# An early turn of the residual between the stages of an eight-core encoder step

## The chip, the cores and the metric

The kernel runs on all 8 cores of one Trainium2 chip, one program for all. The cores do not talk to each other: cores 0 to 3 each produce one tile of 128 frames of the prompt, cores 4 to 7 two running streams each. The metric is the device time in microseconds of the slowest core, as the median of several runs. A profile of one execution comes with it, taken on every core.

## The reference

A tile of 128 tokens with 1024 features goes through two layers. Each is half an FFN, a mixer, and half an FFN again, each between two RMS norms:

```python
def macaron_half(x, g_pre, g_post, w_in, w_out):
    return x + FFN_RES_SCALE * rms_norm(swiglu(rms_norm(x, g_pre), w_in, w_out), g_post)
...
        xp = macaron_half(xp, ng[0], ng[1], ffn_w_in[layer, 0], ffn_w_out[layer, 0])
...
        xp = xp + rms_norm(mp, ng[3])
        xp = macaron_half(xp, ng[4], ng[5], ffn_w_in[layer, 1], ffn_w_out[layer, 1])
```

The mixer of the first layer is forgetting attention beside an RWKV-7 recurrence, whose output `y` is normalised per head, scaled (`rw_ln_g`, `rw_ln_b`), added to a bonus and multiplied by a gate; the mixer of the second layer is a chunked gMLP. Everything is f32.

## The kernel before

**Precision.** Every large product is made of three fp32r products: each operand is split into a high part (ScalarE, Copy, L407 for weights) and a low part (VectorE, a subtraction, L412), and `three` (L436) adds hi*hi, hi*lo and lo*hi in PSUM.

**Weights.** They come as 161 panels of 1 MB (128x2048), in the order of use, issued by SP (L393) into 2 and, from ffn1 on, 6 raw slots. Panel i is split into slot i of 4 pairs `hi`/`lo`; its split waits until PE is done with panel i-4, and a raw slot comes free when its low part is done. `upto(i)` in the code of ScalarE and VectorE splits all panels up to i, so where it stands sets the order of the splits among the other work. A panel is 12 matmuls of 512 columns.

**Stages.** ffn0 (33 panels) and even_in (13) work on four tiles; even_out (4), ffn1 (33), ffn2 (33), gm_in (8), gm_out (4) and ffn3 (33) on the own tile alone. In an FFN, 22 panels make 11 blocks of gate and up columns, 11 panels are the output matrix; ScalarE's Silu for block j stands behind `upto(p0 + 2j + 3)`, so the third and fourth panel are split ahead of the first Silu.

**Between stages** (`act_between`, `dve_between`, `pe_turn_halves`; o numbers the five transitions). The output lies in two PSUM banks. ScalarE squares half 0, splits the two first panels of the next stage, squares half 1 (L538), takes the root (L545); VectorE inverts it, multiplies each half by `g_post` (L561), adds it to x (L576), multiplies x by the next `g_pre` (L583); PE transposes it (L592); ScalarE and VectorE split it into `m_hi`, `m_lo` (L600, L604). The root mean square of the new x itself (L473, L475) is only needed as a row scale later, in the Silu. The gains are loaded by SP (`sp_gain`, L454), 512 KB each.

**Mixer's end.** The recurrence runs in four chunks of 128 tokens, each engine in the order of the tables `RW_DVE`, `RW_ACT`, `RW_PE`, `RW_POOL`. After the last one (`YA1`) the head norm of y runs over ScalarE, PE (`mean`, `var`: products with a 128x128 matrix of heads) and VectorE on all 512 columns at once. PE does two of the four panels of even_out, on the attention half, meanwhile; the other two need y. SP issues four panels, the two state stores and then the gains on one queue.

**gMLP.** v is normalised, multiplied by `ws_t`, gated with u, transposed, split; then gm_out.

**Tables.** ScalarE's function tables are loaded automatically, just in front of the function that needs another set.

## Time and profile before

| | us |
|---|---|
| time, median of 3 runs | 1142.01 (1140.85 to 1144.05) |
| span of the profiled execution, slowest core (core 1) | 1147.9 |
| spans of the eight cores | 1125.6 to 1147.9 |
| PE busy | 1045.6 (91%) |
| VectorE busy | 601.3 (52%) |
| ScalarE busy | 513.1 (45%) |

Busy time is that of core 1. PE is busy nearly throughout; "busy" says nothing on its clock, and the 9% without work are mostly waits at the joints between stages. The profiled execution is one of its own, 5.9 us above the median of the timed runs. A row of the timeline gives start and duration in us, engine, line, what is written and read, and in brackets the idle time before it and what ended it.

### The profile page before, as it was taken

What the parts mean: (1) busy time and instruction counts of PE and PEld (TensorE: products, weight loads), DVE (VectorE), ACT (ScalarE), POOL (GpSimd) and SP (SyncE); (2) the same over time, 40 slices, a digit from 0 to 9 for tenths busy, and PEclk for the clock granted to TensorE, in tenths of its full rate; (3) what the DMA queues carried; (4) which work ended last, traced back from release to release, by engine and by line L of the source; (5) the groups of instructions that cost most, each with busy time, mean ns of one, the idle gap of its engine ahead of it and who ended that gap; (6) DMA issues with size and microseconds to landing.
All of it is one profiled execution on the core that took longest, in us unless ns stands there. A gap on an engine that the chain in (4) does not pass through costs nothing. (4 is left out here: it accounts for less than half of the span.)

```text
span 1147.9 us, 17053 instructions; the slowest of 8 cores (1125.6 to 1147.9 us)
## 1 busy us (share of the span) xinstructions
PE 1045.6 (91%) x7386; PEld 839.5 (73%) x7386; DVE 601.3 (52%) x644; ACT 513.1 (45%) x587; POOL 54.9 (5%) x78
## 2 busy tenths in 40 slices
PE   3999999999999789999989898689998998868996
PEld 2888888888888677788766676478876876656875
DVE  5232333323212636445454534378876887767985
ACT  5222322321212535442444323466656766747764
POOL 0000000000000000301304030000000000000000
PEclk8999999999999889999998989778887999888999
DMA  8223223223232422212241002879997999947993
GB/s 246 78 80 129 91 93 110 79 105 110 74 110 74 132 97 74 75 47 103 76 131 39 2 17 98 246 274 316 338 313 246 328 336 344 319 165 266 319 344 138
DMA packets 29739, 188.27 MB, mean 164 GB/s; under 512 B 4304, under 2 KB 5088, under 8 KB 8544
## 3 DMA queue, kind: packets, MB, share of 16 engines
q1 hardware_dynamic: 29664, 187.17, 48.8%
q8 instruction: 59, 0.97, 0.4%
q14 instruction: 16, 0.13, 0.0%
HBM read 185.30 MB, written 1.86 MB: 163 GB/s over the span
## 5 line engine op out<-in xcount | busy, mean ns | idle before, releaser
L412 DVE TENSOR_TENSOR w_lo<-raw,w_hi 128x2048 fp32r<-128x2048 f32 x87 | 199.0, 2293 | 154.2 <-ACT w_hi L407 154.2
L407 ACT ACTIVATE w_hi<-raw 128x2048 fp32r<-128x2048 f32 x87 | 165.7, 1912 | 217.3 <-PE ps L436 207.2
L436 PE MATMUL ps<-act_hi,w_hi 128*128 128x512 f32 (+2 forms) x528 | 201.4, 381 | 8.9 <-DVE act_lo L509 8.9
L436 PE MATMUL ps<-act_lo,w_hi 128*128 128x512 f32 (+2 forms) x528 | 198.7, 376 | 0.0
L436 PE MATMUL ps<-act_hi,w_lo 128*128 128x512 f32 (+2 forms) x528 | 198.5, 376 | 0.0
L412 DVE TENSOR_TENSOR w_lo<-act_memory,w_hi 128x2048 fp32r<-128x2048 f32 x74 | 167.4, 2288 | 33.6 <-ACT w_hi L407 33.6
L407 ACT ACTIVATE w_hi<-act_memory 128x2048 fp32r<-128x2048 f32 x74 | 139.4, 1911 | 12.0 <-DMA act_memory<-in_panels 10.2
L436 PE MATMUL ps<-w_hi,m_hi 128*128 128x512 f32 x312 | 134.6, 431 | 6.0 <-DVE w_lo L412 3.6
L436 PE MATMUL ps<-w_lo,m_hi 128*128 128x512 f32 x312 | 130.7, 419 | 0.0
L436 PE MATMUL ps<-w_hi,m_lo 128*128 128x512 f32 x312 | 130.4, 418 | 0.0
L436 PEld LDWEIGHTS ps<-act_hi,w_hi 128*128 128x128 f32 x528 | 100.3, 190 | 29.0 <-issue 7.5
L436 PEld LDWEIGHTS ps<-act_lo,w_hi 128*128 128x128 f32 x528 | 100.4, 190 | 18.3 <-issue 0.7
L436 PEld LDWEIGHTS ps<-act_hi,w_lo 128*128 128x128 f32 x528 | 100.3, 190 | 18.3
L694 DVE TENSOR_TENSOR silu_hid<-silu_hid,ps 128x512 f32<-128x512 f32 x22 | 15.1, 688 | 125.4 <-PE ps L436 125.4
L436 PEld LDWEIGHTS ps<-w_hi,m_hi 128*128 128x128 f32 x312 | 64.7, 208 | 21.1 <-DVE w_lo L412 5.1
L436 PEld LDWEIGHTS ps<-w_hi,m_lo 128*128 128x128 f32 x312 | 64.1, 205 | 14.6
L436 PEld LDWEIGHTS ps<-w_lo,m_hi 128*128 128x128 f32 x312 | 64.5, 207 | 12.8
L436 PE MATMUL ps<-w_hi,hid_lo 128*128 128x512 f32 x176 | 69.6, 396 | 0.0
L436 PE MATMUL ps<-w_lo,hid_hi 128*128 128x512 f32 x176 | 69.6, 395 | 0.0
L436 PE MATMUL ps<-w_hi,hid_hi 128*128 128x512 f32 x176 | 69.6, 395 | 0.0
L436 PE MATMUL ps<-w_hi,ht_hi 128*128 128x512 f32 x132 | 55.9, 423 | 7.4 <-DVE w_lo L412 7.3
L436 PE MATMUL ps<-w_hi,ht_lo 128*128 128x512 f32 x132 | 54.4, 412 | 0.0
(313 smaller groups left out, 1264.1 us busy)
## 6 DMA issues: line engine op xcount, KB each, us to landing
raw<-in_panels SPq DMA_DIRECT2D x87, 1024.0 KB, 5.3
act_memory<-in_panels SPq DMA_DIRECT2D x74, 1024.0 KB, 10.6
g_pre<-in_norm_g SPq DMA_DIRECT2D x6, 512.0 KB, 10.1
g_post<-in_norm_g SPq DMA_DIRECT2D x6, 512.0 KB, 12.9
x<-in_x SPq DMA_DIRECT2D x4, 512.0 KB, 9.2
k_cache<-in_k_cache SPq DMA_DIRECT2D x2, 1024.0 KB, 4.9
v_cache<-in_v_cache SPq DMA_DIRECT2D x2, 1024.0 KB, 7.4
consts<-in_consts SPq DMA_DIRECT2D x1, 928.0 KB, 5.3
```

The costliest lines, as they stand in the source:

```text
L407: act.activation(hi[slot][:, :], raw_slots[raw_slot(i)], ACT.Copy).then_inc(s_hi, 1)
L412: dve.tensor_tensor(lo[slot][:, :], raw_slots[raw_slot(i)], hi[slot][:, :].bitcast(F32), ALU.subtract).then_inc(s_lo, 1)
L436: mm = pe.matmul(out, left[a], right[b], start=(first and n == 0), stop=(last and n == 2))
L694: dve.tensor_tensor(hid[:, j % 2, :], silu[:, j % 2, :], ps[:, j % 2 * 4 + 2, :], ALU.mult).then_inc(s_hid, 1)
```

## The change

**Between stages.** Before, the whole chain behind the last matmul was serial: residual, times gain, transpose. Now x, still without the new branch, is multiplied by the next `g_pre` beforehand (`dve_next_gains`, two VectorE operations of 128x1024, the second for `g_post * g_pre`), and turned by plain f32 matmuls with the identity into banks 6 and 7 (`pe_turn_x`) ahead of a late panel of the stage: the last but one of ffn1 and ffn2, the last of even_out and gm_out. The branch is multiplied by the product of gains (`dve_products`) and turned by matmuls whose right side is the identity times the inverse root of each row (`dve_scales`), which add to the same banks. The residual in x is still formed, one half before and one behind the low parts. Seven dummy matmuls stand ahead of the turning. The first panel of a stage does its products with the high part first (`low_last`). ScalarE's tables are loaded by hand (`table`).

**Mixer's end** in halves of 256 columns; scale, shift and bonus are folded into the gate by POOL beforehand.

ScalarE at the transition from gm_out to ffn3, before: L538 squares half 1, L545 is the root, L473 squares the new x, L407 splits panels, L2015 is the first Silu.

```order
L538 ACTIVATE junk,stat<-ps 128x512
L545 ACT_TABLE_LOAD
L545 ACTIVATE stat<-stat 128x1
L600 ACTIVATE m_hi<-ps 128x512 x2
L473 ACTIVATE junk,stat<-x 128x1024
L475 ACTIVATE stat<-stat,eps 128x1
L407 ACTIVATE w_hi<-act_memory 128x2048 x2
L2015 ACT_TABLE_LOAD
L2015 ACTIVATE sil<-ps,stat 128x256
```

The same place now (L564, L571, L499, L419 and L2147 are the same operations):

```order
L564 ACTIVATE junk,stat<-ps 128x512
L571 ACTIVATE stat<-stat 128x1
L657 ACTIVATE m_hi<-ps 128x512 x2
L499 ACTIVATE junk,stat<-x 128x1024
L501 ACTIVATE stat<-stat,eps 128x1
L404 ACT_TABLE_LOAD
L419 ACTIVATE w_hi<-act_memory 128x2048 x2
L2147 ACTIVATE sil<-ps,stat 128x256
```

The load in front of the root is gone, and that of the Silu stands ahead of the two splits instead of behind them.

VectorE near the end of ffn1, before (L412 the low parts of panels, L2027 those of hidden columns, L561 output times gain):

```order
L412 TENSOR_TENSOR w_lo<-act_memory,w_hi 128x2048
L2027 TENSOR_TENSOR ht_lo<-ps,ht_hi 128x256
L412 TENSOR_TENSOR w_lo<-act_memory,w_hi 128x2048 x3
L549 TENSOR_SCALAR stat<-stat 128x1
L561 TENSOR_TENSOR yg<-ps,g_post 128x512
```

And now (L424 and L2160 are these low parts):

```order
L424 TENSOR_TENSOR w_lo<-act_memory,w_hi 128x2048
L2160 TENSOR_TENSOR ht_lo<-ps,ht_hi 128x256
L610 TENSOR_TENSOR xn<-x,g_pre 128x1024
L614 TENSOR_TENSOR xn<-g_post,g_pre 128x1024
L424 TENSOR_TENSOR w_lo<-act_memory,w_hi 128x2048 x3
L575 TENSOR_SCALAR stat<-stat 128x1
L622 TENSOR_TENSOR yp<-ps,xn 128x512
```

The two products with the gains stand between the last hidden low part and the splits of panels 26 to 28 of the stage.

PE at the end of even_out, now (y the mixer's output, xn x times gain, yp the branch times both gains); before, the eight operations on xn stood behind the last panel as transposes:

```order
L461 MATMUL ps<-w_hi,y_lo 128x512 x4
L635 MATMUL ps<-ident,xn 128x128 x8
L448 MATMUL ps<-w_hi,y_hi 128x512
...
L466 MATMUL ps<-ident 128x128 x7
L648 MATMUL ps<-scales,yp 128x128 x8
L458 MATMUL ps<-w_hi,m_hi 128x512
```

The turning of x came to stand ahead of the stage's last panel; dummies and the turning of the branch are behind it.

```diff
+    SQRT, SILU, GELU, TANH_EXP, LN_EXP = ("sqrt_and_others", "silu_and_others", "gelu_and_others", "exp_and_others",
+                                          "natural_log_exp_and_others")
+    tables = [None]
+
+    def table(act, name):
+        if tables[0] != name:
+            act.preload_act_table_set(name)
+        tables[0] = name
+
+    def low_last(pe, out, left, right, first, last, low_ready):
+
+        for b in range(4):
+            for n in range(2):
+                pe.matmul(out, left(b)[0], right(b)[n], start=(first and b == n == 0), stop=False)
+        low_ready(pe)
+        for b in range(4):
+            mm = pe.matmul(out, left(b)[1], right(b)[0], start=False, stop=(last and b == 3))
+        return mm
+
+    def pe_keep_warm(pe, n):
+        for _ in range(n):
+            pe.matmul(ps[:, 3, 0:P], ident[:, :], ident[:, :], start=True, stop=True)
...
-            sp.wait_ge(s_xg, 2 * (n - 2))
+            sp.wait_ge(s_gains, n - 2)
...
-    def dve_next_half(dve, o, half):
-        cols = slice(512 * half, 512 * half + 512)
-        dve.wait_ge(s_xup, TT + o + 1) if half else dve.wait_ge(s_xh, o + 1)
+    def dve_next_gains(dve, o):
         dve.wait_ge(s_gpre, 16 * (pre_tile(8 + o)[1] + 1))
-        dve.tensor_tensor(xn[:, o % 2, cols], x[:, OWN, cols], g_pre[:, cols], ALU.mult).then_inc(s_xg, 1)
+        if o:
+            dve.wait_ge(s_xup, TT + o)
+            dve.wait_ge(s_xgt, o)
+        dve.tensor_tensor(xn[:, 0, :], x[:, OWN, :], g_pre[:, :], ALU.mult).then_inc(s_xg, 1)
+        dve.wait_ge(s_gpost, 16 * (post_of(TT + o)[4] + 1))
+        if o:
+            dve.wait_ge(s_yp, 2 * o)
+        dve.tensor_tensor(xn[:, 1, :], g_post[:, :], g_pre[:, :], ALU.mult).then_inc(s_gains, 1)
+
+    def dve_products(dve, o, half):
+        i, cols = TT + o, slice(512 * half, 512 * half + 512)
+        dve.wait_ge(s_psq, psq_count(i, half))
+        dve.wait_ge(s_gains, o + 1)
+        if o:
+            dve.wait_ge(s_btr, 2 * o)
+        dve.tensor_tensor(yp[:, cols], ps[:, post_of(i)[2][half], :], xn[:, 1, cols], ALU.mult).then_inc(s_yp, 1)
+
+    def dve_scales(dve, o):
+        dve.wait_ge(s_prc, TT + o + 1)
+        if o:
+            dve.wait_ge(s_btr, 2 * o)
+        dve.tensor_scalar(scales[:, :], ident[:, :], stat[:, 7, TT + o:TT + o + 1], None, ALU.mult).then_inc(s_dg, 1)
+
+    def pe_turn_x(pe, o):
+        pe.wait_ge(s_xg, o + 1)
+        if o:
+            pe.wait_ge(s_blo, 2 * o)
+        for k in range(KD):
+            mm = pe.matmul(ps[:, 6 + k // 4, k % 4 * P:k % 4 * P + P], xn[:, 0, k * P:k * P + P], ident[:, :],
+                           start=(k % 4 == 0), stop=False, skip_group_check=True)
+        mm.then_inc(s_xgt, 1)
 
     def pe_turn_halves(pe, o):
+        pe_keep_warm(pe, 6)
+        pe.wait_ge(s_psq, psq_count(TT + o, 1))
+        pe_keep_warm(pe, 1)
+        pe.wait_ge(s_dg, o + 1)
         for half in range(2):
-            pe.wait_ge(s_xg, 2 * o + half + 1)
-            if o:
-                pe.wait_ge(s_blo, 2 * o)
+            pe.wait_ge(s_yp, 2 * o + half + 1)
             for k in range(4):
                 at = 512 * half + k * P
-                mm = pe.transpose(ps[:, 6 + half, k * P:(k + 1) * P], xn[:, o % 2, at:at + P], ident[:, :])
+                mm = pe.matmul(ps[:, 6 + half, k * P:(k + 1) * P], yp[:, at:at + P], scales[:, :],
+                               start=False, stop=True, skip_group_check=True)
             mm.then_inc(s_btr, 1)
...
+        table(act, SQRT)
         upto(31)
...
+        pe_mean(pe, step, 0)
         pe_YA(pe, OWN, step, 1)
-        pe.wait_ge(s_rwa, A["yt1", OWN])
-        step(pe.matmul(ps[:, 3, :], two_heads, y_t, start=True, stop=True), "mean", OWN)
+        pe_var(pe, step, 0)
+        pe_mean(pe, step, 1)
         pe.wait_ge(s_rwd, V["sadd1", OWN])
         pe.wait_ge(s_mlo, 1)
-        pe_mixer_out(pe, "even_out", mixed, ((0, 0, 0),))
-        pe.wait_ge(s_rwa, A["y_sq", OWN])
-        step(pe.matmul(ps[:, 1, :], two_heads, t7, start=True, stop=True), "var", OWN)
+        pe_mixer_out(pe, "even_out", mixed, ((0, 0, 0),), range(2))
+        pe_var(pe, step, 1)
+        pe_mixer_out(pe, "even_out", mixed, ((0, 0, 0),), range(2, 4))
         pe_mixer_out(pe, "even_out", mixed, ((1, 1, 0),))
...
+        act_yt(act, step, 0)
         act_beside(act, upto, AFTER)
+        act_y_square(act, step, 0)
+        act_yt(act, step, 1)
+        act_y_inverse(act, step, 0)
+        act_y_square(act, step, 1)
+        act_y_inverse(act, step, 1)
+        act_y_hi(act, step, 0)
+        act_y_hi(act, step, 1)
+        table(act, SQRT)
         act_beside(act, upto, AFTER + 2)
...
+    def pool_gains(pool, step):
+
+        pool.wait_ge(s_rwd, V["bonus", OWN])
+        pool.wait_ge(s_rwa, A["gate", OWN])
+        pool.wait_ge(s_rwp, L["lt6", OWN])
+        step(pool.tensor_tensor(F4(bonus), F4(bonus), stretch(p_lnb, 4, P), ALU.add), "beta", OWN)
+        pool.wait_ge(s_rwp, L["beta", OWN])
+        step(pool.tensor_tensor(bonus, bonus, gate, ALU.mult), "beta_gate", OWN)
+        pool.wait_ge(s_rwp, L["beta_gate", OWN])
+        step(pool.tensor_tensor(F4(gate), F4(gate), stretch(p_lng, 4, P), ALU.mult), "gain_gate", OWN)
 
...
-    def pe_mixer_out(pe, stage, left, order):
+    def pe_mixer_out(pe, stage, left, order, parts=range(4), low_ready=None):
 
         for m, n, half in order:
             i = FIRST[stage] + m
+            if m == 3:
+                pe_turn_x(pe, 3 if stage == "gm_out" else 0)
             pe.wait_ge(s_lo, i + 1)
-            for b in range(4):
+            if low_ready and (m, n, half) == order[0]:
+                low_last(pe, ps[:, 4 + n, :], lambda b: left(4 * half + b), lambda b: [a[:, b, :] for a in blocks(i)],
+                         half == 0, half == 1, low_ready).then_inc(s_mm, 1)
+                continue
+            for b in parts:
                 k = 4 * half + b
                 mm = three(pe, ps[:, 4 + n, :], left(k), [a[:, b, :] for a in blocks(i)], k == 0, k == KD - 1)
-            mm.then_inc(s_mm, 1)
+            if parts[-1] == 3:
+                mm.then_inc(s_mm, 1)
 
     def mixed(k):
         return [a[:, k % 4, :] for a in ((fox_hi, fox_lo) if k < 4 else (y_hi, y_lo))]
...
+            if m == 0:
+                pe.wait_ge(s_xup, TT + FFN_AFTER[f - 1] + 1)
+            if m == FF_T // 2 - 2 and f < 3:
+                pe_turn_x(pe, f)
...
+        table(act, SQRT)
         upto(p0 + 2 * FF_B + 3)
         hidden_hi(FF_B - 1)
...
             act_pre(act, 8 + o)
+            table(act, GELU if o == 2 else SILU)
...
+    def dve_residual_half(dve, o, half):
+        dve_gain(dve, TT + o, half)
+        dve_add_half(dve, o, half)
 
     def dve_between(dve, o, end, upto):
         i = TT + o
         small = STAGE_END[o][1]
+        more = o < OUTS - 1
+        if more:
+            dve_next_gains(dve, o)
         upto(end - small + 1)
         dve_bias(dve, i)
-        dve_gain(dve, i, 0)
+        dve_products(dve, o, 0) if more else dve_gain(dve, i, 0)
         upto(end + 2)
-        dve_post_root(dve, i)
-        dve_add_half(dve, o, 0)
-        if o < OUTS - 1:
-            dve_next_half(dve, o, 0)
-        dve_gain(dve, i, 1)
-        dve_add_half(dve, o, 1)
-        if o < OUTS - 1:
-            dve_next_half(dve, o, 1)
-            for half in range(2):
-                dve_turned_half(dve, o, half)
+        if more:
+            dve_post_root(dve, i)
+            dve_scales(dve, o)
+            dve_products(dve, o, 1)
+            dve_residual_half(dve, o, 0)
+            dve_turned_half(dve, o, 0)
+            dve_turned_half(dve, o, 1)
+            dve_residual_half(dve, o, 1)
             dve_pre_root(dve, 8 + o)
+        else:
+            dve_post_root(dve, i)
+            dve_add_half(dve, o, 0)
+            dve_gain(dve, i, 1)
+            dve_add_half(dve, o, 1)
...
-        pe.wait_ge(s_glo, 1)
+        pe.wait_ge(s_ghi, 1)
         pe_mixer_out(pe, "gm_out", lambda k: [a[:, k, :] for a in (m_hi, m_lo)],
-                     ((0, 0, 0), (1, 0, 1), (2, 1, 0), (3, 1, 1)))
+                     ((0, 0, 0), (1, 0, 1), (2, 1, 0), (3, 1, 1)), low_ready=lambda e: e.wait_ge(s_glo, 1))
 
...
+        table(act, SQRT)
         upto(G0 + 6)
         act.wait_ge(s_mean, 1)
         act.activation(junk[:, :], v[:, :], ACT.Square, bias=stat[:, 2, 12:13], accum_out=stat[:, 3, 12:13])\
            .then_inc(s_vsq, 1)
         act.wait_ge(s_vsq, 1)
         act.activation(stat[:, 4, 12:13], stat[:, 3, 12:13], ACT.Sqrt, bias=eps[:, 3:4], scale=1 / D).then_inc(s_vrt, 1)
+        table(act, GELU)
         upto(G0 + 7)
...
-        sp.wait_ge(s_rwe, len(E))
+        sp.wait_ge(s_rwe, E["YA1", OWN])
...
-        pe.wait_ge(s_rwd, len(V))
-        pe_mixer_out(pe, "even_out", mixed, ((2, 0, 1), (3, 1, 1)))
+        pe.wait_ge(s_rwa, A["hi1", OWN])
+        pe_mixer_out(pe, "even_out", mixed, ((2, 0, 1), (3, 1, 1)), low_ready=lambda e: e.wait_ge(s_rwd, len(V)))
```

## Rows read from the trace of the kernel before

**Rows 1.** All cores: span, and mean granted clock of TensorE.
```profile
core 1: 1147.9 us, clock 0.933
...
core 5: 1131.5 us, clock 0.955
```

**Rows 2.** Timeline of core 1, gm_out to ffn3: start, us, engine, line, tiles.
```profile
1033.02 0.60 ACT L538 ACTIVATE junk<-ps 128x512 f32<-128x512 f32 x1 [1.89 <-PE ps L436]
...
1033.72 1.28 ACT L545 ACT_TABLE_LOAD   x1
...
1035.02 0.29 ACT L545 ACTIVATE stat<-stat 128x1 f32<-128x1 f32 x1
...
1040.03 0.78 PE L436 MATMUL ps<-w_hi,m_hi 128*128 128x512 f32 x1
...
1040.91 1.05 ACT L473 ACTIVATE junk<-x 128x1024 f32<-128x1024 f32 x1
...
1042.28 3.71 ACT L407 ACTIVATE w_hi<-act_memory 128x2048 fp32r<-128x2048 f32 x2
...
1044.21 4.50 DVE L412 TENSOR_TENSOR w_lo<-act_memory,w_hi 128x2048 fp32r<-128x2048 f32 x2 [1.64 <-ACT w_hi L407]
...
1046.91 0.40 PE L436 MATMUL ps<-w_hi,m_hi 128*128 128x512 f32 x1
```

**Rows 3.** Timeline of core 1, ffn2 to gm_in; then a stretch (busy, clock, DMA).
```profile
972.75 0.60 ACT L538 ACTIVATE junk<-ps 128x512 f32<-128x512 f32 x1 [2.38 <-PE ps L436]
...
982.01 3.70 ACT L407 ACTIVATE w_hi<-act_memory 128x2048 fp32r<-128x2048 f32 x2
...
980.00:985.00 5.00, 5.00 (x14) 3.90 (x14) 1.92 (x3) 4.82 (x6) 0.00 (x0) 0.52 0.96 301
```

**Rows 4.** Core 5, waits in 803 to 836; stretches of cores 5 and 1.
```profile
ACT w_hi L407 <- DMA act_memory<-in_panels: 7.9, 7, 1.8
...
800.00:835.00 35.00, 33.07 (x142) 25.34 (x142) 27.54 (x18) 21.36 (x18) 0.00 (x0) 1.00 1.01 343
...
756.00:850.00 94.00, 92.24 (x362) 76.11 (x362) 72.65 (x53) 61.19 (x54) 0.00 (x0) 0.81 0.93 312
```

**Rows 5.** Core 1, by line: ns min/median/max, first and last start.
```profile
L2113 PE MATMUL ps<-v,ws_t x16: 272/275/275, 1005.9 to 1007.6; 128*128 128x128 f32 x16
...
L488 DVE SCALAR_TENSOR_TENSOR xn<-x,stat,g_pre x8: 1283/1285/1286, 8.7 to 400.8; 128x1024 f32<-128x1024 f32 x8
...
L583 DVE TENSOR_TENSOR xn<-x,g_pre x8: 691/691/692, 747.2 to 1038.5; 128x512 f32<-128x512 f32 x8
```

**Rows 6.** Core 1, mixer's end to ffn1: timeline, a stretch, the load of g_pre.
```profile
733.82 0.80 PE L436 MATMUL ps<-w_hi,y_hi 128*128 128x512 f32 x1 [5.02 <-DVE y_lo L1908]
...
721.00:733.00 12.00, 7.79 (x28) 5.38 (x28) 2.77 (x4) 6.80 (x10) 0.00 (x0) 0.88 1.01 300
...
L454 SPq DMA_DIRECT2D g_pre<-in_norm_g x1: 339/339/339, 725.8 to 725.8; - x1
...
DMA to landing us min/median/max: 12.1/12.1/12.1
...
743.48 0.59 ACT L538 ACTIVATE junk<-ps 128x512 f32<-128x512 f32 x1
...
753.16 3.69 ACT L407 ACTIVATE w_hi<-act_memory 128x2048 fp32r<-128x2048 f32 x2
```

**Rows 7.** Timeline of core 5, VectorE in ffn1 ahead of panel 26.
```profile
825.35 0.42 DVE L2027 TENSOR_TENSOR ht_lo<-ps,ht_hi 128x256 fp32r<-128x256 f32 x1
826.22 2.29 DVE L412 TENSOR_TENSOR w_lo<-act_memory,w_hi 128x2048 fp32r<-128x2048 f32 x1 [0.45 <-ACT w_hi L407]
829.85 2.29 DVE L412 TENSOR_TENSOR w_lo<-act_memory,w_hi 128x2048 fp32r<-128x2048 f32 x1 [1.34 <-ACT w_hi L407]
```

**Rows 8.** Core 1, gMLP: a wait of PE; timeline of ScalarE and VectorE.
```profile
PE ps L436 <- DVE m_lo L2178: 2.4, 1, 2.4
...
997.23 1.28 ACT L2137 ACT_TABLE_LOAD   x1
...
1025.76 0.15 DVE L549 TENSOR_SCALAR stat<-stat 128x1 f32<-128x1 f32 x1 [9.26 <-ACT junk L538]
```

More of the change, by code:

```diff
@@ L83 @@
         inject_a+!""".split(),
-    "last": """gk0 gk1 tn2 qn2 tn3 qn3 tn4 qn4 tn5 qn5 qn6 u0 sadd0 s0 out_a inject_b u1 sadd1 s1 yc yn y_bonus y_gate
-        lo""".split(),
+    "last": """gk0 gk1 tn2 qn2 tn3 qn3 tn4 qn4 tn5 qn5 qn6 u0 sadd0 s0 out_a inject_b u1 sadd1 s1 yc0 yg0 yc1 yg1 yn0 y0 yn1 y1 lo0
+        lo1""".split(),
 }
@@ L103 @@
     "main": "lt3a lt3 lt4a lt4 lt5a lt5 lt6a lt6 rk+! lt2a+ lt2+".split(),
-    "last": "lt3a lt3 lt4a lt4 lt5a lt5 lt6a lt6".split(),
+    "last": "lt3a lt3 lt4a lt4 lt5a lt5 lt6a lt6 beta beta_gate gain_gate".split(),
 }
@@ L659, in act_ffn0 @@
                 upto(t - TT + 1)
+        table(act, SILU)
         for j in range(FF_T):
@@ L1582, in pe_YA, with pe_mean, pe_var @@
         step(mm, f"YA{c}", X)
+    def pe_mean(pe, step, c):
+        pe.wait_ge(s_rwa, A[f"yt{c}", OWN])
+        step(pe.matmul(ps[:, 3, 256 * c:256 * c + 256], two_heads, F4(y_t)[:, :, part(c)], start=True, stop=True),
+             f"mean{c}", OWN)
+    def pe_var(pe, step, c):
+        pe.wait_ge(s_rwa, A[f"y_sq{c}", OWN])
+        step(pe.matmul(ps[:, 2, 256 * c:256 * c + 256], two_heads, F4(t7)[:, :, part(c)], start=True, stop=True),
+             f"var{c}", OWN)
     def pe_mixer(pe):
@@ L1680, in act_mixer @@
         act_sigmoid(act, 0, step, 1)
+        table(act, LN_EXP)
         act_decays(act, 0, step)
@@ L1693, in act_mixer @@
             if more:
+                table(act, TANH_EXP)
                 act_tanh_w(act, X + 1, step)
@@ L1976, in pe_ffn @@
                 if j == 0:
-                    pe.wait_ge(s_blo, 2 * FFN_AFTER[f - 1] + h + 1)
+                    turned = 2 * FFN_AFTER[f - 1] + h + 1
+                    pe.wait_ge(s_bhi, turned)
+                    low_last(pe, ps[:, B % 2, :], lambda b: [a[:, 4 * h + b, :] for a in (m_hi, m_lo)],
+                             lambda b: [a[:, b, :] for a in blocks(i)], h == 0, h == 1,
+                             lambda e: e.wait_ge(s_blo, turned)).then_inc(s_mm, 1)
+                    continue
                 for b in range(4):
@@ L2102, in pe_gmlp @@
                 if q == 0:
-                    pe.wait_ge(s_blo, 2 * 2 + h + 1)
+                    turned = 2 * 2 + h + 1
+                    pe.wait_ge(s_bhi, turned)
+                    low_last(pe, ps[:, GM_BANK[q], :], lambda b: [a[:, 4 * h + b, :] for a in (m_hi, m_lo)],
+                             lambda b: [a[:, b, :] for a in blocks(i)], h == 0, h == 1,
+                             lambda e: e.wait_ge(s_blo, turned)).then_inc(s_mm, 1)
+                    continue
                 for b in range(4):
@@ L2146, in act_gmlp @@
                            scale=stat[:, 2, 10:11]).then_inc(s_u, 1)
+        table(act, SQRT)
         upto(G0 + 10)
```

92 lines of the change are left out of this document (56 added, 36 removed).

## The prediction, made before the changed kernel was run

> **What bounds the kernel now.** I read the spans first: core 1 is the slowest at 1147.9 us, core 5 needs 1131.5, and the difference is TensorE's granted clock [rows 1]. Then I read the five places where one stage's output becomes the next stage's input, in the order of time on all engines. Call S the moment when ScalarE starts the second Square of a stage's output, just behind the stage's last matmul. Between gm_out and ffn3 S is 1033.02. Behind it come a table load, the root, the residual, the turning on PE, and at 1040.03 PE starts the first panel of ffn3: a bubble of 7.0 us. This bubble is what the change attacks. The reader should look at something else in the same rows: PE cannot run far into the new stage. Only its first two panels are split before S. The third one is split by ScalarE at 1042.28 (S + 9.26), because the square of the new x (1040.91) stands ahead of it, and by VectorE at 1044.21, done at S + 13.5. PE begins the third panel at 1046.91, only 0.4 us after it is ready [rows 2]. The transition from ffn2 to gm_in has the same distance, 972.75 to 982.01, again 9.26 [rows 3], and the one from ffn1 to ffn2 is built alike. So the **third panel's split**, not the first panel's start, sets the pace behind a transition.
>
> A second bound: in the later part of an FFN the panels themselves come just in time. On core 5 ScalarE waited for DMA seven times between 803 and 836 us, at a DMA share of 1.01 [rows 4]. That queue restarts, after the transition, when the third panel's slot comes free, which is the same moment again. On core 1 PE ran at a granted clock of 0.81 in 756 to 850 and was itself the limit there [rows 4].
>
> **The bubble, new order.** From S: Square and accumulate 0.7, root 0.3 (its table load, 1.28, is gone), reciprocal, a diagonal of 128x128 (0.3, an estimate under half of the 0.69 of 512 columns [rows 5]), then the turning. A plain f32 product of 128 columns is two MATMUL rows; 16 of them went from 1005.9 to 1007.6, so 8 blocks cost 1.8 us at full clock [rows 5]. VectorE does the second product (0.69), then gain and add of half 0 (1.4), two low parts (1.4), gain and add of half 1 (1.4). PE's first panel can start at about S + 3.5, a gain of 3.5. But x is complete at S + 6.3; ScalarE then squares it (1.4 with the root), **loads the Silu table (1.28), which used to stand behind the two splits and now stands ahead of them**, and splits the third panel at S + 9.15, against 9.26. So each transition gives 0.1 us, not 3.5. PE idles some 4 us before panel three instead of before panel one. Three late transitions: **-0.3**.
>
> **Mixer's end and even_out.** The halves, the POOL products and the dropped table loads take away PE's wait of 5.02 us at 733.82 [rows 6]: with 256-column steps of about 0.4 us each I get the last high part at 727 and PE through the first three panels at about 732. PE then meets the new turning of x, which needs g_pre. That load is queued behind four panels and the state stores: DMA share 1.01 in 721 to 733, g_pre lands at 725.8 + 12.1 = 737.9 [rows 6]. Issuing it 3.5 us earlier does not move it ahead of what was queued before, and VectorE waits for the state stores, queued ahead of it, anyway. So x times gain is ready at 737.9 + 1.3 = 739.2; the turning runs on a PE that has idled 7 us, at half clock, 3.6; the last panel 3.7 (an estimate: half of the 6.9 from 1040.03 to 1046.91, and a slow start); the stage ends near 746.7. S was 743.48 (ScalarE had been splitting) and becomes 746.7. The third split moves from 743.48 + 9.68 = 753.16 to 755.9, +2.8 us; some of it falls into slack of PE. **+1.5** (0 to +2.8). The saving of the mixer's end is spent waiting here.
>
> **Turning x inside ffn1, ffn2, gm_out.** 1.8 us of PE each, one panel before the end. In gm_out PE waits there for the split of the last panel, which covers it; in ffn1 and ffn2 it stands in front of the last but one panel, whose split is ready, so nothing covers it: **+3.6**.
>
> **VectorE's two gain products.** 128x1024 from SBUF, 1.28 each [rows 5], 2.6 together, placed between the last hidden low part and the split of panel 27 of the stage. Idle time there on core 5: 0.45 in front of the next split and 1.34 in front of the one behind it [rows 7]. PE follows closely behind these splits, so up to 2.6 - 0.45 = 2.1 us shows, and less where DMA or the slow clock leaves slack. The same stretch gets a table load on ScalarE ahead of two splits. Lower end 0.7 (core 1, ffn1), upper 2.1; I take 1.5, between them and nearer to core 5. Queued behind the products are the splits for which PE waits. Twice: **+3.0** (+1.4 to +4.2). In gm_out VectorE idles for 9.26 us there [rows 8]: nothing. In ffn3 only the table load is added: **+0.7** (0 to 1.28).
>
> **gMLP.** PE waited 2.4 us for m_lo [rows 8]; starting on the high parts gives about 1.3 of it. Of the tables, the sqrt load (997.23) moves ahead of the split of panel 7 and the Gelu load joins it ahead of panel 8, so two loads stand where one stood, paid by an earlier Gelu: +0.2. **-1.1**.
>
> **Ends.** The last root loses its load, and nothing is beside it: **-1.3**. The one at ffn0's end: VectorE is splitting until just then: **-0.4**. In the mixer 13 loads become 8, but one comes in front of each chunk's token copies; I cost it at nothing, PE having other matmuls there, 1.5 either way. The dummies run while PE would wait: nothing.
>
> **Clock.** After the 7 us bubble in front of gm_in PE was granted 0.52 in 980 to 985 [rows 3], so a 4 us wait in front of panel three may bring the lower level again. Where DMA paces the stage it is absorbed; in ffn1 and gm_in it is not: 0 to +4, **+0.8** taken, as the dummies hold the clock across the first part. The Trainium skill (TensorE: Matmul & The Clock Gate, "HAM oscillation") says that PE falls back to the lower clock again and again when its bursts are shorter than the waits between them; by it the upper end, +4, would be paid. The Trainium skill (ScalarE: Activation LUTs, "What ACT_TABLE_LOAD costs") prices a switch at 1.28 us plus a drain of 1.38; by it the load ahead of the third split would cost 2.66 and each transition would lose. This trace disagrees: the root starts at 1035.02, 0.02 us behind the 1.28 us load of 1033.72 [rows 2].
>
> Sum: -0.3 + 1.5 + 3.6 + 3.0 + 0.7 - 1.1 - 1.3 - 0.4 + 0.8 = **+6.5 us** on 1147.9. The timed median is 1142.0, 5.9 below this one execution, whose core 1 ran slow; I put the same difference on it: 1148.5.
>
> **Rivals.**
> A, as summed: 1148.5; with lower ends 1144, with upper ends 1157. 0.50.
> B, *the added work is hidden*: the transfers queue five deep in late ffn1 and ffn2, so that 2 x (1.8 + 1.5) = 6.6 of the sum vanishes: 1142. For it: ScalarE waits for DMA there. Against it: they come just in front of the stage's end, with no panels left to catch up. 0.20.
> C, *the bubbles' gain lands*, faster: if panel three were ready when PE is, each late transition gives 3.5, and about 1.3 of clock: 14.4 off, instead of 0.3 off and 0.8 on: 1134. It decides at the third split: it would have to start near S + 6. Against: x itself is complete only then. 0.17.
> D, *the clock drops in every new wait*: sum +9.7, 1152. 0.10.
> E, it does not do what it says: the turning accumulates late or PE stalls on it more than computed, above 1157: 0.03.
>
> **Chances.** About 0.3% (3.4 us) is what a measurement can tell from no change. Slower 0.59 (A nearly whole, D, E), same 0.23 (B and the lower edge of A), faster 0.18 (C and a bit of B). The range 1139 to 1157 leaves out C and E.
>
> **What would show it.** Right: first panel at S + 3.5, split of panel three on ScalarE at S + 9.1, and a new PE wait of about 4 us "until w_lo" in front of panel three; x times gain at 739 in even_out with PE waiting 6 us for it; 16 plain matmuls of 1.8 us near the end of ffn1 and ffn2; the wait in front of panel 27 longer by 1 to 2 us. Wrong: panel three split before S + 8, g_pre landing before 735, or PE never idle behind a transition.

## The result, and the profile after

The changed kernel took 1149.69 us (median of 4 runs, 1148.15 to 1152.41), the one before 1141.78 beside it: ratio 1.0062, 95% interval 1.0046 to 1.0077. This ratio and those below leave out slow runs, in which half of the chip's cores stood at a lower clock and took over 1% longer, or the whole run over 1.5% longer than the kernel's fastest. The forecast was 1148.5. The size is right; of the terms below it several are not, and they made up for each other. Panels written in digits (26, 29) are counted from 0 within their stage, as in the code; the prediction's panel 27 is panel 26 here. "Panel three" is a stage's third, as there.

Two cores of the changed kernel, by span and granted clock (the mean level that TensorE's throttle allowed, 1.00 being full speed):

```profile
core 0: 1147.9 us, clock 0.963
...
core 5: 1137.7 us, clock 0.965
```

Before, the cores stood at 0.933 to 0.961 [rows 1]. Core 1 of that profile ran ffn1 at 0.81 [rows 4]. In the changed kernel's profile every core has 0.961 or more.

**A transition**, ffn1 to ffn2 on core 5: first ScalarE, then PE, as start, duration, engine, line, and in brackets the idle time ahead.

```profile
850.47 0.60 ACT L564 ACTIVATE junk<-ps 128x512 f32<-128x512 f32 x1 [3.15 <-PE ps L448]
...
851.19 0.29 ACT L571 ACTIVATE stat<-stat 128x1 f32<-128x1 f32 x1
...
856.96 1.06 ACT L499 ACTIVATE junk<-x 128x1024 f32<-128x1024 f32 x1 [2.21 <-DVE x L602]
...
858.46 1.28 ACT L404 ACT_TABLE_LOAD   x1
859.75 3.71 ACT L419 ACTIVATE w_hi<-raw 128x2048 fp32r<-128x2048 f32 x2
```

```profile
854.00 0.47 PE L458 MATMUL ps<-w_hi,m_hi 128*128 128x512 f32 x1
...
864.14 0.77 PE L448 MATMUL ps<-w_hi,m_hi 128*128 128x512 f32 x1 [4.36 <-DVE w_lo L424]
```

And the stretch behind it (length, then busy us of PE, its weight loads, VectorE, ScalarE, POOL; granted clock; DMA share; GB/s):

```profile
864.00:869.50 5.50, 5.36 (x13) 4.24 (x14) 5.50 (x4) 3.42 (x2) 0.00 (x0) 0.50 0.68 238
```

S is 850.47. The first panel starts at S + 3.5, where [rows 2] had 7.0. ScalarE reaches the third split at S + 9.28; [rows 2, 3] have 9.26. PE waits 4.36 us for it, and the stretch shows what follows: panel three runs at 0.50, the lower of the two clock levels. From its first to its last matmul's start it takes 4.2 to 4.5 us at the four transitions (medians of eight cores), against 2.5 to 2.6 in the kernel before.

**Even_out** on core 0, PE and VectorE, then the load of g_pre there and on core 5. The landing line holds both gains; the shorter time is g_pre's:

```profile
741.31 1.22 DVE L610 TENSOR_TENSOR xn<-x,g_pre 128x1024 f32<-128x1024 f32 x1 [11.84 <-DMA g_pre<-in_norm_g]
742.59 3.78 PE L635 MATMUL ps<-ident,xn 128*128 128x128 f32 x16 [8.92 <-DVE xn L610]
```

```profile
L480 SPq DMA_DIRECT2D g_pre<-in_norm_g x1: 637/637/637, 725.0 to 725.0; - x1
...
DMA to landing us min/median/max: 16.2/16.5/16.8
```

```profile
L480 SPq DMA_DIRECT2D g_pre<-in_norm_g x1: 371/371/371, 718.8 to 718.8; - x1
...
DMA to landing us min/median/max: 13.3/13.7/14.2
```

PE stands still for 8.92 us for a gain that arrives 16.2 us after its issue; [rows 6] had 12.1. The turning needs 3.78 us, where it takes 1.95 at full clock (the row of 842.91 below).

**The end of ffn1** on core 5, VectorE, then PE:

```profile
822.00 1.22 DVE L610 TENSOR_TENSOR xn<-x,g_pre 128x1024 f32<-128x1024 f32 x1
823.14 1.22 DVE L614 TENSOR_TENSOR xn<-g_post,g_pre 128x1024 f32<-128x1024 f32 x1
824.27 4.49 DVE L424 TENSOR_TENSOR w_lo<-act_memory,w_hi 128x2048 fp32r<-128x2048 f32 x2
```

```profile
819.38 0.50 PE L448 MATMUL ps<-w_hi,ht_hi 128*128 128x512 f32 x1 [0.32 <-DVE w_lo L424]
826.61 0.50 PE L448 MATMUL ps<-w_hi,ht_hi 128*128 128x512 f32 x1 [1.36 <-DVE w_lo L424]
837.24 0.50 PE L448 MATMUL ps<-w_hi,ht_hi 128*128 128x512 f32 x1 [2.10 <-DVE w_lo L424]
842.91 1.95 PE L635 MATMUL ps<-ident,xn 128*128 128x128 f32 x16
```

Three places, three terms: 0.32 us behind the table load, 1.36 behind the products, and a turning that takes 1.7 us of PE (842.91 to the next matmul at 844.61).

**gMLP** on core 5: ScalarE, then the two PE waits.

```profile
986.54 1.28 ACT L404 ACT_TABLE_LOAD   x1
987.83 1.92 ACT L419 ACTIVATE w_hi<-raw 128x2048 fp32r<-128x2048 f32 x1
...
991.22 1.28 ACT L404 ACT_TABLE_LOAD   x1
992.52 1.92 ACT L419 ACTIVATE w_hi<-act_memory 128x2048 fp32r<-128x2048 f32 x1
```

```profile
992.13 0.50 PE L448 MATMUL ps<-w_hi,m_hi 128*128 128x512 f32 x1 [0.94 <-DVE w_lo L424]
996.81 0.50 PE L448 MATMUL ps<-w_hi,m_hi 128*128 128x512 f32 x1 [1.62 <-DVE w_lo L424]
```

### The profile page after: what moved, and what is told of

Read it like the earlier page. It is cut to its first block and busy times, and to the rows that moved or that the text cites. A ratio compares the mean times of both kernels' runs of the same rounds, so it can differ in the third digit from the quotient of the medians.

```text
span 1147.9 us, 17393 instructions; the slowest of 8 cores (1136.7 to 1147.9 us)
## 1 busy us (share of the span) xinstructions
PE 1046.0 (91%) x7542; PEld 841.7 (73%) x7542; DVE 609.3 (53%) x661; ACT 506.0 (44%) x581; POOL 58.5 (5%) x81
## 5 line engine op out<-in xcount | busy, mean ns | idle before, releaser
L424 DVE TENSOR_TENSOR w_lo<-raw,w_hi 128x2048 fp32r<-128x2048 f32 x87 | 198.6, 2289 | 155.4 <-ACT w_hi L419 155.3
L419 ACT ACTIVATE w_hi<-raw 128x2048 fp32r<-128x2048 f32 x87 | 165.9, 1913 | 216.1 <-PE ps L448 208.8
L424 DVE TENSOR_TENSOR w_lo<-act_memory,w_hi 128x2048 fp32r<-128x2048 f32 x74 | 167.7, 2288 | 29.9 <-ACT w_hi L419 29.4
L419 ACT ACTIVATE w_hi<-act_memory 128x2048 fp32r<-128x2048 f32 x74 | 139.9, 1913 | 18.1 <-DMA act_memory<-in_panels 18.0
L448 PE MATMUL ps<-w_hi,m_hi 128*128 128x512 f32 x276 | 115.5, 419 | 20.2 <-DVE w_lo L424 20.2
L448 PE MATMUL ps<-w_hi,m_lo 128*128 128x512 f32 x276 | 112.0, 406 | 0.0
L448 PE MATMUL ps<-w_lo,m_hi 128*128 128x512 f32 x276 | 112.0, 406 | 0.0
L448 PEld LDWEIGHTS ps<-w_hi,m_hi 128*128 128x128 f32 x276 | 54.3, 197 | 34.1 <-DVE w_lo L424 13.3
L448 PEld LDWEIGHTS ps<-w_hi,m_lo 128*128 128x128 f32 x276 | 54.1, 196 | 13.0
L448 PE MATMUL ps<-w_hi,ht_hi 128*128 128x512 f32 x132 | 53.5, 405 | 10.2 <-DVE w_lo L424 10.2
L448 PEld LDWEIGHTS ps<-w_lo,m_hi 128*128 128x128 f32 x276 | 54.2, 196 | 11.3
L448 PE MATMUL ps<-w_hi,ht_lo 128*128 128x512 f32 x132 | 52.0, 394 | 0.0
```

What stands on the lines that cost most here:

```text
L419: act.activation(hi[slot][:, :], raw_slots[raw_slot(i)], ACT.Copy).then_inc(s_hi, 1)
L424: dve.tensor_tensor(lo[slot][:, :], raw_slots[raw_slot(i)], hi[slot][:, :].bitcast(F32), ALU.subtract).then_inc(s_lo, 1)
L448: mm = pe.matmul(out, left[a], right[b], start=(first and n == 0), stop=(last and n == 2))
```

## The experiments

**How to compare them.** The runs went to three further chips, and there the kernel before had many more cores that spend a whole stage at a granted clock of 0.81 (some 10 us each); so beside the ratio the table gives the median span of the cores whose mean clock was 0.95 or more, over all runs, and how many cores were under 0.945. "Median" is that of all runs on the further chips.

```
kernel             runs  lowest, median us  ratio to before (95%)      span, clock >= 0.95   cores < 0.945
before             4+45  1140.9, *          -                          1134.0 to 1134.3      282 of 360 *
changed            4+10  1147.8, 1154.8     1.0062 / 0.9937 (below)    1144.2 and 1142.0     0 of 32, 12 of 80
e1 gains first     6     1142.0, 1156.3                                1136.9                10 of 48
e2 third early     4     1137.1, 1147.4                                1122.5                5 of 32
e3 turn covered    4     1144.8, 1153.9                                1138.8                6 of 32
e4 Silu load late  4     1142.0, 1145.7                                1134.9                4 of 32
e5 before, third   10    1154.1, 1165.1     1.0023 (0.9974 to 1.0072)  1139.1                52 of 80
e6 products, POOL  10    1149.8, 1155.6     0.9951 (0.9912 to 0.9989)  1144.3                9 of 80
e7 combination     4     1125.7, 1126.1     0.9725 (0.9647 to 0.9803)  1119.7                3 of 32
e8 no dummies      5     1146.9, 1149.6     0.9890 (0.9853 to 0.9928)  1142.6                4 of 40
e9 before, warm    11    1146.0, 1160.4     0.9941 (0.9867 to 1.0016)  1131.3                37 of 88
e10 turn late      4     1145.0, 1147.3     0.9891 (0.9817 to 0.9965)  1141.2                2 of 32
e11 combination 2  4     1123.5, 1129.1     0.9703 (0.9626 to 0.9781)  1116.1                15 of 32
* on the three further chips, 45 runs: 52 of 56, 150 of 200, 80 of 104 cores; medians 1164.6, 1162.0, 1161.9
  e1 to e4 ran on one chip, the changed kernel again and e5 to e7 on the next, e8 to e11 on the last
```

Two weaknesses of this table. Few cores of the kernel before reach 0.95: 4, 49 and 24 on the three chips. And the changed kernel did not run on the chip of e1 to e4, nor on that of e8 to e11, so their spans are compared with its 1144.2 and 1142.0 from the two other chips; what carries the readings is the waits in the traces, which differ little from chip to chip.

**The changed kernel again.**

> The changed kernel itself, unedited, as the yardstick for the other runs on the same chip: 1148 to 1151, median core's span near 1143, PE waits of 4.2 to 4.4 us ahead of panel three of each stage, the products with the gains 1.2 us each on VectorE ahead of panel 26.

On this chip: ratio 0.9937 (0.9867 to 1.0007) of the kernel before, whose runs took 1151.4 and more. The change's own lowest time and its waits are as expected (1147.8; 4.2 to 4.4 us); the median of its ten runs is 1154.8. What moved is the kernel before: 150 of its 200 cores stayed under 0.945. Cores at 0.95 or more compare as on the first chip: 1134.0 against 1142.0, 8 us slower. So the sign of the timed comparison hangs on how often a chip grants 0.81.

**e1, gains first.**

```diff
-        sp_panels(sp, EVEN_END + 4, EVEN_END + 9)
+        sp_panels(sp, EVEN_END + 4, EVEN_END + 5)
         sp_states(sp)
         sp.wait_ge(s_rwe, E["YA1", OWN])
         sp_gain(sp, 0, 2)
         sp_gain(sp, 1, 1)
+        sp_panels(sp, EVEN_END + 5, EVEN_END + 9)
```

> The changed kernel with one edit: SP issues the two state stores and the gains g_pre and g_post of the first transition ahead of panels 51 to 54 instead of behind them. Theory (the queue): x times gain at the end of even_out starts when g_pre lands, 741.2 on core 0 and 732.1 on core 5, because four panels of 1 MB stand in front of it. With the gains first it should land near 726 and the product start right behind the low parts of y, near 730; PE's wait of 8.92 us (core 0) goes to under 2, even_out ends 7 to 11 us earlier on every core, and the spread between cores falls, since it is a race in the queue. Time about 1142 (1139 to 1145), 7 us under the 1149.7 of the change. Rival (cost only moves): panels 51 to 54 and everything behind them land 3 to 4 us later, the FFN is paced by DMA and gives it back: 1147 to 1150, with PE waiting longer late in ffn1.

The landing on core 0, and VectorE there:

```profile
L480 SPq DMA_DIRECT2D g_pre<-in_norm_g x1: 339/339/339, 721.9 to 721.9; - x1
...
DMA to landing us min/median/max: 4.1/5.1/6.2
```

```profile
727.58 1.22 DVE L610 TENSOR_TENSOR xn<-x,g_pre 128x1024 f32<-128x1024 f32 x1
```

The gain lands after 4.1 us instead of 16.2, and nothing waits for it. Even_out takes 13.7 us on every core, where the changed kernel needs 20.3 to 25.8. Panel three of ffn1 starts 28.6 us after even_out's first matmul (37.3 in the changed kernel, median), and ffn1 gives back 1.7: 5 to 7 us in the span. The queue is shown as the cause.

**e2, panels three and four early.** In `act_between` (VectorE has the first line's counterpart):

```diff
-        upto(end + 2)
+        upto(end + 3)
         act_post_half(act, i, 1)
         act_post_root(act, i)
         ...
                 act_turned_half(act, o, half)
+            upto(end + 4)
             act_pre(act, 8 + o)
```

> The changed kernel with one edit at every transition: panel three of the next stage is split (ScalarE and VectorE) before the second Square, panel four behind the turned halves and before the square of the new x. Theory (third panel): PE's wait of 4.2 to 4.4 us in front of panel three is only the order of the splits. It should go to under 1 us at all four transitions, PE should run at full clock through panel three (last start to first start 2.6 us instead of 4.3), and the transfers restart about 10 us earlier. 4 x (4.3 + 1.5) = 23 us at most, of which late DMA waits take back some: time 1132 (1127 to 1138). Rival (paced by DMA anyway): what the transition gives comes back as waits of ScalarE for DMA in the late part of each FFN, only T0 and T2 keep theirs: 1142 to 1146. Second rival: VectorE's low part of panel three delays the scales and the products, so that the first panel starts 2 us later: 1146.

ffn1 to ffn2 on core 1, ScalarE, and the stretches of panels one to four:

```profile
848.39 1.91 ACT L419 ACTIVATE w_hi<-raw 128x2048 fp32r<-128x2048 f32 x1 [2.09 <-PE ps L448]
851.20 0.60 ACT L564 ACTIVATE junk<-ps 128x512 f32<-128x512 f32 x1 [0.90 <-PE ps L448]
...
855.67 1.91 ACT L419 ACTIVATE w_hi<-raw 128x2048 fp32r<-128x2048 f32 x1
857.98 1.06 ACT L499 ACTIVATE junk<-x 128x1024 f32<-128x1024 f32 x1 [0.41 <-DVE x L602]
```

```profile
853.00:861.00 8.00, 7.92 (x42) 6.78 (x43) 6.13 (x10) 5.87 (x8) 0.00 (x0) 1.00 1.00 372
861.00:866.00 5.00, 5.00 (x24) 4.06 (x23) 4.07 (x4) 3.94 (x3) 0.00 (x0) 1.00 0.83 252
```

ScalarE had been idle at both places. No wait ahead of panel three on any core, and a clock of 1.00 through it. The span falls by some 20 us, from 1142.0 or 1144.2 to 1122.5, near the most that was expected: DMA did not take it back. The first panels start 0.3 to 2.2 us later (medians), as the second rival had it, and it shows little in the sum. The time missed the expected 1132 (1137.1 to 1148.4): cores 2 and 3, one pair, stood at 0.93 to 0.96 in these runs and set it.

**e5, the same edit in the kernel before.**

> The kernel before with the same edit as the run of the early third panel: panel three split ahead of the second Square, panel four ahead of the square of the new x. Theory (third panel): in the kernel before, the residual chain (7 us) is the bound of the transition and panel three comes only 0.4 us after PE could start it, so the edit by itself gives 0 to 1 us per transition, plus what an earlier restart of the transfers gives: median core 1129 to 1133 (1132.8 in the profile of before), time 1137 to 1142. Then the early turn together with the early third panel is worth about 8 to 10 us over the early third panel alone. Rival (the edit and not the early turn is the gain): the kernel before with the edit falls as far as the changed one did, median core near 1123.

ffn1 to ffn2 on core 0, where ffn1's last matmul started at 849.37: ScalarE, then VectorE.

```profile
850.73 1.91 ACT L407 ACTIVATE w_hi<-raw 128x2048 fp32r<-128x2048 f32 x1 [0.55 <-DMA raw<-in_panels]
852.55 0.58 ACT L538 ACTIVATE junk<-ps 128x512 f32<-128x512 f32 x1
...
854.53 0.29 ACT L545 ACTIVATE stat<-stat 128x1 f32<-128x1 f32 x1
```

```profile
852.67 2.29 DVE L412 TENSOR_TENSOR w_lo<-raw,w_hi 128x2048 fp32r<-128x2048 f32 x1 [0.16 <-ACT w_hi L407]
854.88 0.16 DVE L554 RECIPROCAL stat<-stat 128x1 f32<-128x1 f32 x1
```

The same second Square in the kernel before, 0.5 us behind the last matmul (860.74):

```profile
861.21 0.60 ACT L538 ACTIVATE junk<-ps 128x512 f32<-128x512 f32 x1 [4.38 <-PE ps L436]
```

Against expectation it costs 5 us (1139.1 against 1134.0). Here ScalarE waited for the third panel's transfer and was still splitting it when the stage ended, so the second Square came 3.2 us behind the last matmul. The reciprocal follows the root at once, 5.5 us behind that matmul instead of 2.8, and there the whole residual chain hangs on it. Over the eight cores the Square is later at three of the four transitions (medians 3.6, 2.9 and 1.3 us behind the last matmul instead of 1.8, 0.4 and 0.4); at the fourth it is in time, and VectorE's low part holds the reciprocal back by 1.0 us. In e2 the split was done before the Square was due. So neither half gains alone: the early turn costs 8 to 10 us, the early third panel 5, both together bring 12.

**e4, the Silu load behind the splits.** `table(act, SILU)` moves from `act_between` to behind the first `upto` of the FFN (Gelu likewise in the gMLP).

> The changed kernel with the Silu (or Gelu) table load of each transition put back behind the splits of panels three and four. Theory (third panel): the third split starts 1.28 us earlier, at 8.0 us behind the second Square instead of 9.3, PE's wait in front of panel three is 3.0 instead of 4.3, at four transitions; the Silu comes 0 to 1 us later but PE has work. 3 to 5 us lower: 1146 (1144.5 to 1148). Rival (paced by DMA, or the Silu is the bound): the four times 1.28 us do not show, 1149 to 1150.

PE's wait is 2.8 to 3.0 us instead of 4.2 to 4.4, as expected, and panel three kept its full clock in 7 of 32 cases. Span 1134.9, some 8 us under the change, more than 4 x 1.3: the clock is in it (the four third panels take 15.0 us in place of 17.7). The DMA rival falls.

**e3 and e10, where x is turned.** e3 puts `pe_turn_x` two panels earlier, ahead of the panel for whose split PE waits 2.1 us (`m == FF_T // 2 - 4`); e10 behind the last panel, in place of six dummies.

> The changed kernel with the early turning of x in ffn1 and ffn2 two panels earlier, ahead of panel 29 of the stage, where PE waits 2.1 us for a split, instead of ahead of panel 31, which is ready. Theory (uncovered PE work): 1.5 to 1.8 us of turning goes into that wait, twice: time 3 us lower, 1146.5 (1145.5 to 1148). Rival (DMA or the splits pace the last panels): PE merely waits elsewhere in the last four panels, and the time stays within 0.5 us of 1149.7.

> The changed kernel with the turning of x moved from a late panel of the stage to right behind the last panel, in place of six of the dummies. Theory (PE work in front of ready panels): the 1.5 us go from ffn1 and ffn2 into a stretch where PE waits 1.8 us for the scales anyway, 3 us less; in even_out the last panel no longer waits for g_pre, so it ends 3 us earlier than the turning, and the stage's end comes 3 to 4 us earlier: sum 6 us, about 1143 to 1145 where the change needs 1150. The first panel of each stage starts at most 0.3 us later. Rival (x must be turned early to gain): the turning delays the branch's products, first panels start 1.5 us later at four places, and the sum is zero.

e3: the wait of 2.10 becomes 0.32 and the turning (1.95 us) lies inside it; span 1138.8, 3 to 5 us less. e10: ffn1 and ffn2 are some 2 us shorter each, as expected, but even_out's gain failed. Its last panel ended 11 us earlier, and PE then waited for g_pre:

```profile
736.87 3.79 PE L635 MATMUL ps<-ident,xn 128*128 128x128 f32 x16 [4.91 <-DVE xn L610]
744.57 3.31 PE L648 MATMUL ps<-scales,yp 128*128 128x128 f32 x16 [3.49 <-DVE scales L628]
```

Panel three started 36.6 us after even_out's first, against 37.3, and ffn3 took 1.5 to 2.3 us more, for which no cause is shown. Sum 1 to 3 us instead of 6.

**e6, products on POOL.** `dve_next_gains` becomes a loop of POOL behind its mixer work.

> The changed kernel with both products with the gains (x times g_pre, g_post times g_pre) on the engine POOL instead of VectorE, all else as it was. Theory (VectorE ahead of panel 26): the low part of panel 26 comes 2 us earlier, PE's waits of 1.2 to 1.4 us ahead of panel 26 in ffn1 and ffn2 go, 2 to 3 us lower than the unedited change. Rival (paced by DMA): the panels land no sooner, PE waits the same time a few panels later, within 0.7 us of it. At even_out the product on POOL may take 2 to 4 us where VectorE took 1.2, and that one is on the path: +1 to +3 us there, so the sum may come out at zero; the rows of each place tell them apart.

On core 2, POOL, then VectorE:

```profile
801.44 2.42 POOL L610 TENSOR_TENSOR xn<-x,g_pre 128x1024 f32<-128x1024 f32 x1 [63.65 <-DMA g_pre<-in_norm_g]
803.82 4.45 POOL L614 TENSOR_TENSOR xn<-g_post,g_pre 128x1024 f32<-128x1024 f32 x1
```

```profile
801.67 4.34 DVE L424 TENSOR_TENSOR w_lo<-raw,w_hi 128x2048 fp32r<-128x2048 f32 x1 [0.48 <-ACT w_hi L419]
805.93 4.49 DVE L424 TENSOR_TENSOR w_lo<-act_memory,w_hi 128x2048 fp32r<-128x2048 f32 x1
```

PE's wait ahead of panel 26 is gone (1.25 and 1.18 to 0.00), but the span stays: 1144.3. The two engines slow each other: 4.34 and 4.49 us for a low part of 2.29, and 4.45 for POOL's second product, which takes 2.36 in even_out where VectorE is not beside it. Even alone POOL needs 2.34 us for x times gain, VectorE 1.22. The Trainium skill ("Trainium Architecture — The Big Picture", "What this means for kernel authors") says that these two engines share a port that one of them locks. The rows agree that each holds the other up (4.34 against 2.29, 4.45 against 2.36); whether by a lock they do not tell. Neither theory comes out clean: the VectorE term is real at its place, and this remedy pays it elsewhere.

**e8, no dummies.** The calls of `pe_keep_warm` are taken out.

> The changed kernel without the seven dummy matmuls of each transition, all else as it was. Theory (the clock as forecast): PE idles 3.5 us instead of 1.8 in front of the first panel of a stage; the rows of that panel go from a pitch of 0.24 us to 0.3 to 0.44 us, 1 to 2 us per transition, but PE waits 4.3 us for panel three behind it anyway, so nearly all of it goes into that wait (4.3 becomes about 2.5): within 1 us of the unedited change. Rival (dummies matter for the time): 4 to 8 us slower.

No effect on the time (1142.6). Not even the first panel slows: its matmuls keep a pitch of 0.24 us on every core, but for one core at one transition. The turning of the branch comes soon enough.

**e9, the kernel before with its bubbles filled.** 20 dummies ahead of `pe_turn_halves`, 4 behind each half.

> The kernel before with dummy matmuls in its 7 us bubbles: 20 ahead of the turning of each transition and 4 behind each half, nothing else. Theory (the bubble and the clock): on other chips the kernel before runs whole stages at a granted clock of 0.81 on many cores (0.91 to 0.93 over the span) where the changed one keeps 0.96; if an idle TensorE followed by a full start brings that level on, this kernel should show 0.955 or more on most cores and a time 8 to 10 us under the kernel before, and even without it the first panel's rows run at 0.24 instead of 0.33 to 0.44, 1 to 2 us per transition: time 0.990 of before. Rival (the granted clock has nothing to do with the bubbles): as many cores at 0.91 to 0.93 as before, the time within 4 us of before.

First panels run at a pitch of 0.24 instead of 0.32 to 0.44; span 1131.3, 3 us less. Cores under 0.945: 37 of 88 against 80 of 104 of the kernel before on the same chip. Fewer, but far from gone, and the ratio's interval holds 1. That idle bubbles bring on the 0.81 is supported, not shown.

**e7 and e11, combinations.** e7: e1, e2, e3 and e6 together, panel 29 split ahead of the first Square, table loads of the FFN's end and the gMLP behind the splits. e11: the same with x turned behind the last panel and the products back on VectorE:

```diff
         upto(end - small + 2)
         if more:
             dve_next_gains(dve, o)
```

> Everything that helped, in one kernel: gains ahead of panels 51 to 54, panels three and four split early, the products on POOL, the turning of x ahead of panel 29, the split of panel 29 ahead of the first Square of a stage's end (PE waits 2.1 us for it otherwise), and the table loads in the FFN's end and the gMLP behind the splits. If the savings add up: median core of the early third panel 1122.5, less 8 (gains), 3 (products), 4 (turning, panel 29), 2 (tables) = 1105; time of the slowest core 1112 (1108 to 1120). Rival (paced by DMA): 111 panels of 1 MB at about 3.1 us are 344 us from 716, so that the stages end no earlier than near 1090 anyway, and half of these savings come back as waits for DMA late in each FFN: 1122 to 1128.

> The combination again, with what the earlier runs taught: gains ahead of panels 51 to 54, panels three and four split early, turning of x behind the last panel, panel 29 split ahead of the first Square, the two products with the gains on VectorE but behind that split (where VectorE waits for the Square), table loads behind the splits. Theory: the products on POOL lengthened VectorE's own work next to them, so leaving them on VectorE in an idle place saves 1 us per stage over the earlier combination: median core 1116 to 1120 in the same chip state (1119.8 in its undisturbed runs), time 1120 to 1125. Rival (paced by DMA and by the granted clock): as soon as PE has no waits left, stages run at 0.81 more often and the time stays at 1126 or above.

Both beat both kernels: e7 0.9725, e11 0.9703 of the kernel before beside them, and e11's lowest run, 1123.5, is below every run of either. Between the two the intervals overlap. The spans of cores at full clock fell to 1119.7 and 1116.1, well above the 1105 that adding the savings up had given for e7; its time (1125.7) is that of its rival, 1122 to 1128 with DMA as the pace, at a DMA share of 0.99 and 1.00 in the rows below. How much is DMA's and how much the clock's is not shown. The granted clock takes its share: 20 of 32 cores in each were under 0.955, where the cores without a 0.81 stretch in the two profiles stood at 0.963 and more. A stretch of cores 0 and 4 of e7:

```profile
750.00:850.00 100.00, 94.21 (x427) 76.68 (x426) 86.40 (x63) 68.68 (x60) 8.91 (x2) 0.97 1.00 341
```

```profile
750.00:850.00 100.00, 99.11 (x397) 82.14 (x396) 81.94 (x55) 66.89 (x57) 6.79 (x2) 0.81 0.99 342
```

Core 0 does 427 matmul rows, core 4 only 397, with less idle time.

## Why the forecast came out, step by step

Medians of eight cores, before to after: the median span went from 1132.8 to 1143.3, +10.5. The slowest core is the same 1147.9 in both profiles, by accident: core 1 of before had an 0.81 stage in it. The forecast used that core and took off the 5.9 us between it and the timed median, which happened to fit: by luck +6.5 stands beside +7.9 in the timed runs and +10.5 in the median span. One sum of the forecast is off: its upper ends add up to +12.8, which is 1155 and not 1157.

- **The third panel sets the pace: right.** S + 9.28 against S + 9.15 forecast, PE's wait 4.2 to 4.4 against 4. e2 and e4 show the cause. From the stage's last matmul to panel three's first: 14.6 to 13.7, 14.6 to 13.6 and 13.8 to 13.8 us. Forecast was 0.1 each. The two larger gains come from the kernel before: its first panel ran slow (4.2 and 4.5 us from first to last matmul, now 2.6), so PE reached panel three 1.1 and 1.0 us after it was ready; on the forecast's place, gm_out to ffn3, that was 0.3.
- **The clock: the step that failed.** It took +0.8 (0 to 4), for panel three in ffn1 and gm_in only. Panel three ran at the lower level at all four transitions, 17.7 us for the four of them instead of 10.2, so 7.5 (medians). The upper end was too low too. The reason given, that the dummies hold the clock, played no part (e8); the wait ahead of panel three is what counts (e2, e4). In ffn2 nearly all of it shows in the stage's length, in ffn1 and ffn3 only part; that DMA took up the rest is not shown. The Trainium skill's rule ("TensorE: Matmul & The Clock Gate", "HAM oscillation"), cited for the upper end, speaks of bursts shorter than the waits between them. These rows agree that the clock falls in such a wait, but the burst was the longer of the two: 5.8 us of matmuls (854.00 to 859.78) ahead of a wait of 4.36.
- **Even_out: right mechanism.** g_pre behind four panels, shown by e1. Landing 732 to 741 against 737.9, PE's wait 3.6 to 9.0 us against 6. On four cores it landed before 735, which the forecast had named a sign of being wrong; PE waited there too, 3.6 to 6.3 us, so the sign was set too high and the mechanism stands. Even_out took 3.8 us more (median), but panel three of ffn1 started only 0.4 later (36.9 to 37.3 us after even_out's first) where +1.5 was taken. What was missed is the spread: the landing differs by 9 us between cores, and the slowest core carries the late one (25.8 us of even_out on core 0, 20.3 on core 6).
- **Turning x: right.** 1.5 to 1.7 us per stage against 1.8; e3 and e10 take it away.
- **Products and table load: right.** Waits of 1.2 to 1.4 and 0.3 to 0.5 us, 1.5 forecast. With turning and clock, 1.7 + 1.5 + 2.0 = 5.2 for ffn2, where +5.3 was measured (92.6 to 97.9 from panel three's start to the end); in ffn1 +3.7 (94.0 to 97.7), in ffn3 +1.0 (92.7 to 93.7) where table load and clock make 2.1.
- **gMLP: half right.** -1.1 forecast, +1.4 measured (45.07 to 46.46 from panel three to the end). Of this +2.0 is panel three's clock (2.6 to 4.5 us), which the forecast had in its clock term; without it -0.6 is left. The wait for m_lo fell from 2.4 to 1.1 as said. But the two table loads cost more than the +0.2 taken: 0.94 us of new wait and 1.62 in place of 1.25, 1.3 together.
- **Ends.** Last root -1.3 as forecast (7.84 to 6.57 us). Until even_out +0.8 instead of -0.4; the cause is open. All these pieces add up to +9.4 of the +10.5; medians do not add exactly.

Rival C (bubbles' gain lands, 1134) named the condition, panel three ready near S + 6. e2 made it true and the cores at full clock fell to 1122.5. Rival D, the clock drops in every new wait, happened in fact, as part of the sum; it had been given 0.10. The Trainium skill's price of a table switch ("ScalarE: Activation LUTs", "What ACT_TABLE_LOAD costs"), with a drain on top of 1.28 us, is again not seen: the split at 859.75 starts 0.01 us behind the load of 858.46.

## What to carry to other kernels

When a bubble is shortened, look at the next thing that each engine does in its order: here it was the third panel, and splitting it early, where ScalarE was idle, was worth 20 us on top of the early turn, and cost 5 without it, where the split stood in the way of the chain. A load for which the next stage waits goes ahead of bulk transfers on its queue. Read the granted clock of every core before comparing two kernels, and on more than one chip: a comparison by the slowest core can change its sign with it.
